# First stage: rows ahead of the filters' layers, the memory's values by feature, remainders on VectorE

### Which function is being tuned?

```python
mem_n = rms_norm(mem, mem_norm_g)                  # 256 rows of memory
u = rms_norm(h, mix_norm_g[0])
proj = u @ hy_w_in[0]                              # (1024, 2560)
main_in, cq = proj[..., :2304], proj[..., 2304:]
k_taps = hyena_filters(T, w1, b1, w2, b2, w3, freq)
# in hyena_filters:
h = sin(fr * (feats @ w1 + b1))
h = sin(fr * (h @ w2 + b2))
h = (h @ w3).reshape(L, 2, 2, 768)                 # then decay, norm, spectra
# in the cross attention of layers 0 and 1:
mk, mv = split(mem_n @ w_mem_kv[i], 2, axis=-1)    # keys and values, 256 features each
```

### What was edited?

The rows' loads and their work stand ahead of the filters' layers on every engine, and the second layer moves behind the first projection block on TensorE, behind the second on ScalarE. The interleaving with the spectra starts four steps later. The values blocks come first among the memory's blocks, are computed like the keys (by feature, 256 moving columns), evicted, turned by two transposes (`vt`), evicted again and stored. The remainders of the memory's weight blocks are taken by VectorE instead of GpSimd, with a semaphore of their own.

```diff
     first = [("hy", f, half, part) for f in range(20) for half in range(2) for part in range(2)]
-    first += [("turn", 8), ("turn", 9)] + [("kv", b) for b in range(8)]
+    first += [("turn", 8), ("turn", 9), ("kv", 0)]
+    for n in range(4):
+        first += [("kv", n + 1), ("vt", n)]
+    first += [("kv", n) for n in (5, 6, 7)]
...
+class SplitWeights(Weights):
+    def __init__(self, P, srcs, K, width, used, turn, **kw):
+        super().__init__(P, srcs, K, width, used, **kw)
+        self.turn, self.w_lo_v = turn, P.sem("w_lo_v")
+    def split(self, i):
+        return self.w_lo.at(i + 1) if i < self.turn else self.w_lo_v.at(i - self.turn + 1)
+    def load(self, e, i):
+        if i >= self.nraw:
+            e.wait_ge(*self.split(i - self.nraw))
+        e.dma_start(self.raw_of(i), self.srcs[i]).then_inc(*self.w_in[i % self.nraw].dma())
+    def lo(self, e, i):
+        if i < len(self.srcs):
+            o = self.block(i)
+            e.wait_ge(*self.w_hi.at(i + 1))
+            e.tensor_tensor(o.lo, self.raw_of(i), o.hi.bitcast(F32), ALU.subtract
+                            ).then_inc(*(self.w_lo if i < self.turn else self.w_lo_v).inc())
...
-    W = Weights(P, [wview(w_in)[:, :, c * 128:c * 128 + 128] for c in range(20)]
-                + [wview(w_kv[b // 4])[:, :, b % 4 * 128:b % 4 * 128 + 128] for b in range(8)], 8, 128,
-                lambda b: mm.at(2 * b + 2 if b < 20 else 21 + b), nraw=2)
+    kv_blocks = [(0, 256), (0, 384), (1, 256), (1, 384), (0, 0), (0, 128), (1, 0), (1, 128)]
+    schedule = front_schedule()
+    use = {s: 40 + i for i, s in enumerate(s for s in schedule if s[0] in ("kv", "vt"))}
+    W = SplitWeights(P, [wview(w_in)[:, :, c * 128:c * 128 + 128] for c in range(20)]
+                     + [wview(w_kv[l])[:, :, c:c + 128] for l, c in kv_blocks], 8, 128,
+                     lambda b: mm.at(2 * b + 2 if b < 20 else use["kv", b - 20] + 1), 20, nraw=2)
...
+        load_x(e, 0)
+        e.dma_start(grow[:], row_bc(g, D)).then_inc(*g_in.dma())
+        load_x(e, 1)
+        load_x(e, 2)
...
-        load_x(e, 0)
-        e.dma_start(grow[:], row_bc(g, D)).then_inc(*g_in.dma())
-        load_x(e, 1)
-        load_x(e, 2)
         W.load(e, 0)
+        load_x(e, 3)
         W.load(e, 1)
+        for t in range(4, 8):
+            load_x(e, t)
         load_w3(e, 0)
-        for t in range(3, 8):
-            load_x(e, t)
...
             if f == 0:
                 e.wait_ge(*u_lo.at(8 * half + 8))
-                e.wait_ge(*l_arg.at(2))
...
-    def kv_mm(e, b):
-        i, w = 40 + b, W.block(20 + b)
-        e.wait_ge(*W.w_lo.at(21 + b))
+    def kv_mm(e, n):
+        i, w = use["kv", n], W.block(20 + n)
+        e.wait_ge(*W.split(20 + n))
         e.wait_ge(*ev.at(i - 1))
-        if b == 0:
+        if n == 0:
             e.wait_ge(*u_lo.at(20))
-        for t in range(1 if b % 4 < 2 else 2):
-            for k in range(8):
-                if b % 4 < 2:
-                    m = mm3(e, ps[:, i % 2, 0:256], w[:, k, :], uT[:, k, 0:256], k == 0, k == 7)
-                else:
-                    m = mm3(e, ps[:, i % 2, t * 128:(t + 1) * 128], uT[:, k, t * 128:(t + 1) * 128], w[:, k, :], k == 0, k == 7)
+        for k in range(8):
+            m = mm3(e, ps[:, i % 2, 0:256], w[:, k, :], uT[:, k, 0:256], k == 0, k == 7)
         m.then_inc(*mm.inc())
-    def kv_a(e, b):
-        i, f = 40 + b, 20 + b
+    def kv_a(e, n):
+        i, f = use["kv", n], 20 + n
         e.wait_ge(*mm.at(i + 1))
         raw_free(e, f)
         e.activation(raw[f % 2][:, 0:256], ps[:, i % 2, 0:256], ACT.Copy).then_inc(*ev.inc())
         W.hi(e, f + 1)
-    def kv_store(e, b):
-        f, j = 20 + b, b % 4
-        e.wait_ge(*ev.at(41 + b))
-        if j < 2:
-            dst, src = mkD[b // 4, j * 128:(j + 1) * 128, :], raw[f % 2][:, 0:256]
+    def values_mm(e, n):
+        i = use["vt", n]
+        e.wait_ge(*ev.at(use["kv", n] + 1))
+        e.wait_ge(*ev.at(i - 1))
+        for t in range(2):
+            m = e.transpose(ps[:, i % 2, t * 128:(t + 1) * 128], raw[n % 2][:, t * 128:(t + 1) * 128], P.ident[:])
+        m.then_inc(*mm.inc())
+    def values_a(e, n):
+        i = use["vt", n]
+        e.wait_ge(*mm.at(i + 1))
+        e.activation(raw[n % 2][:, 512:768], ps[:, i % 2, 0:256], ACT.Copy).then_inc(*ev.inc())
+    def kv_store(e, n):
+        l, c = kv_blocks[n]
+        f = 20 + n
+        if n >= 4:
+            e.wait_ge(*ev.at(use["kv", n] + 1))
+            e.dma_start(mkD[l, c:c + 128, :], raw[f % 2][:, 0:256]).then_inc(*kv_out[f % 2].dma())
         else:
-            dst = mvD[b // 4].rearrange("(a p) n -> p a n", p=128)[:, :, (j - 2) * 128:(j - 1) * 128]
-            src = raw[f % 2][:, 0:256].rearrange("p (a n) -> p a n", a=2)
-        e.dma_start(dst, src).then_inc(*kv_out[f % 2].dma())
+            e.wait_ge(*ev.at(use["vt", n] + 1))
+            e.dma_start(mvD[l].rearrange("(a p) n -> p a n", p=128)[:, :, c - 256:c - 128],
+                        raw[f % 2][:, 512:768].rearrange("p (a n) -> p a n", a=2)).then_inc(*kv_out[f % 2].dma())
     def tensor(e):
-        layer_mm(e, 0)
         for t in range(3):
             turn_mm(e, t)
-        layer_mm(e, 1)
+        layer_mm(e, 0)
         for t in range(3, 8):
             turn_mm(e, t)
-        for s in schedule:
+        for n, s in enumerate(schedule):
+            if n == 4:
+                layer_mm(e, 1)
             if s[0] == "hy":
                 hy_mm(e, *s[1:])
...
     def vector(e):
         e.memset(ones[:], 1.0).then_inc(*init.inc())
+        for t in range(8):
+            scale(e, t)
+            if t:
+                turn_lo(e, t - 1)
+        turn_lo(e, 7)
         layer_v(e, 0)
-        for t in range(3):
-            scale(e, t)
-        turn_lo(e, 0)
-        layer_v(e, 1)
-        for t in range(3, 8):
-            scale(e, t)
-            turn_lo(e, t - 2)
-        h_split_lo(e)
-        turn_lo(e, 6)
-        turn_lo(e, 7)
         scale(e, 8)
         scale(e, 9)
+        layer_v(e, 1)
         for s in schedule:
             if s[0] == "hy" and s[2:] == (1, 1):
                 hy_v(e, s[1])
+                if s[1] == 1:
+                    h_split_lo(e)
+                if s[1] == 19:
+                    W.lo(e, 20)
...
+            elif s[0] == "kv":
+                W.lo(e, 21 + s[1])
     def scalar(e):
-        for t in range(3):
+        for t in range(8):
             stats(e, t)
+            if t:
+                turn_hi(e, t - 1)
+            if t == 3:
+                W.hi(e, 0)
+        turn_hi(e, 7)
         layer_a(e, 0)
-        turn_hi(e, 0)
-        for t in range(3, 8):
-            stats(e, t)
-            turn_hi(e, t - 2)
-            if t == 4:
-                layer_a(e, 1)
-                h_split_hi(e)
-                w3_split_hi(e, 0)
-                W.hi(e, 0)
-        turn_hi(e, 6)
-        turn_hi(e, 7)
         stats(e, 8)
         stats(e, 9)
+        w3_split_hi(e, 0)
         for s in schedule:
             if s[0] == "hy" and s[3] == 1:
                 hy_a(e, s[1], s[2])
+                if s[1:] == (1, 1, 1):
+                    layer_a(e, 1)
+                    h_split_hi(e)
...
     def gpsimd(e):
+        W.lo(e, 0)
         w3_split_lo(e, 0)
-        W.lo(e, 0)
         for s in schedule:
             if s[0] == "hy" and s[3] == 1:
                 if s[2] == 0:
-                    W.lo(e, s[1] + 1)
+                    if s[1] < 19:
+                        W.lo(e, s[1] + 1)
                 else:
                     hy_out(e, s[1])
...
-            elif s[0] == "kv":
-                W.lo(e, 21 + s[1])
+            elif s[0] == "kv" and s[1] >= 4:
+                kv_store(e, s[1])
+            elif s[0] == "vt":
                 kv_store(e, s[1])
     P.run(sync, tensor, vector, scalar, gpsimd)
```

More of the change, by code:

```diff
@@ L440, in phase_front @@
     init = P.sem("init")
-    W = Weights(P, [wview(w_in)[:, :, c * 128:c * 128 + 128] for c in range(20)]
-                + [wview(w_kv[b // 4])[:, :, b % 4 * 128:b % 4 * 128 + 128] for b in range(8)], 8, 128,
-                lambda b: mm.at(2 * b + 2 if b < 20 else 21 + b), nraw=2)
+    kv_blocks = [(0, 256), (0, 384), (1, 256), (1, 384), (0, 0), (0, 128), (1, 0), (1, 128)]
[4 more added lines that the diff above has]
+                     lambda b: mm.at(2 * b + 2 if b < 20 else use["kv", b - 20] + 1), 20, nraw=2)
     even, odd = (ps[:, i:i + 2, :].rearrange("p b (j n) -> p (b j) n", j=2) for i in (4, 6))
-    schedule = front_schedule()
     def load_x(e, t):
@@ L571, in layer_mm @@
         for half in range(2):
-            e.matmul(ps[0:64 * (i + 1), half, :], wt, src[:, half * 512:half * 512 + 512], start=True, stop=True
+            e.matmul(ps[0:64 * (i + 1), 2 + half, :], wt, src[:, half * 512:half * 512 + 512], start=True, stop=True
                      ).then_inc(*l_mm.inc())
@@ L579, in layer_v @@
             e.wait_ge(*l_mm.at(2 * i + half + 1))
```

(48 more changed lines are left out.)

### What does the profiler show before the change?

The page is one execution under the profiler, slowest core; times in us unless marked ns, Lnnn a source line. Parts: engine busy times, 40 slices in busy tenths (PEclk is TensorE's granted clock), DMA queues, the critical chain, the costliest instruction groups (busy, mean ns, idle before and its releaser), DMA issues. The chain is left out here.

```text
span 4876.0 us, 50815 instructions
## 1 busy us (share of the span) xinstructions
PE 3735.7 (77%) x19462; PEld 3175.7 (65%) x19462; DVE 3001.0 (62%) x4312; ACT 1874.8 (38%) x2611; POOL 913.2 (19%) x590
## 2 busy tenths in 40 slices
PE   7998676567899675886749996886765999756577
PEld 5787565457888574774648885674654988634466
DVE  5454498547778329997367775525864026578844
ACT  4122110425677214665137665424543222222222
POOL 2333222011111001000111110221112332233311
PEclk8998788888999787998879998898887999977789
DMA  4332322347999320001459998220033222133351
GB/s 133 100 111 84 133 74 75 126 167 252 346 354 352 112 68 26 10 10 36 150 186 348 351 350 277 69 76 13 20 124 100 94 85 100 64 130 108 112 189 44
DMA packets 363849, 677.47 MB, mean 139 GB/s; under 512 B 59287, under 2 KB 215191, under 8 KB 358488
## 3 DMA queue, kind: packets, MB, share of 16 engines
q1 hardware_dynamic: 334280, 565.41, 34.0%
q0 software_dynamic: 29328, 108.81, 6.7%
HBM read 551.59 MB, written 122.55 MB: 138 GB/s over the span
## 5 line engine op out<-in xcount | busy, mean ns | idle before, releaser
L1622 DVE TENSOR_TENSOR w_lo<-w_raw,w_hi 128x1536 fp32r<-128x1536 f32 (+1 forms) x344 | 642.9, 1904 | 206.3 <-ACT w_hi L1616 205.8
L1616 ACT ACTIVATE w_hi<-w_raw 128x1536 fp32r<-128x1536 f32 (+1 forms) x352 | 563.9, 1606 | 277.8 <-DMA w_raw<-in_exp_w_down 114.8
L185 PE MATMUL ps<-uT_hi,w_hi 128*128 128x512 f32 (+1 forms) x976 | 391.8, 401 | 19.7 <-POOL w_lo L370 17.2
L186 PE MATMUL ps<-uT_lo,w_hi 128*128 128x512 f32 (+1 forms) x976 | 384.8, 394 | 0.0
L187 PE MATMUL ps<-uT_hi,w_lo 128*128 128x512 f32 (+1 forms) x976 | 384.5, 394 | 0.0
L185 PE MATMUL ps<-w_hi,xT_hi 128*128 128x384 f32 x1024 | 351.4, 343 | 25.7 <-DVE xT_lo L1754 15.8
L187 PE MATMUL ps<-w_hi,xT_lo 128*128 128x384 f32 x1024 | 344.6, 337 | 0.0
L186 PE MATMUL ps<-w_lo,xT_hi 128*128 128x384 f32 x1024 | 344.6, 336 | 0.0
L185 PE MATMUL ps<-w_hi,uT_hi 128*128 128x256 f32 (+1 forms) x1024 | 295.6, 289 | 33.3 <-POOL w_lo L370 26.5
L185 PE MATMUL ps<-w_hi,y_hi 128*128 128x512 f32 x640 | 252.9, 395 | 82.1 <-DVE w_lo L370 82.1
L187 PE MATMUL ps<-w_hi,uT_lo 128*128 128x256 f32 (+1 forms) x1024 | 296.3, 289 | 0.0
(11 more groups left out here) (460 smaller groups left out, 9400.9 us busy)
## 6 DMA issues: line engine op xcount, KB each, us to landing
w_raw<-in_exp_w_gate SPq DMA_DIRECT2D x128, 768.0 KB, 8.5
w_raw<-in_exp_w_up SPq DMA_DIRECT2D x128, 768.0 KB, 5.9
w_raw<-in_exp_w_down SPq DMA_DIRECT2D x96, 1024.0 KB, 12.4
w_raw<-in_ssd_w_in SPq DMA_DIRECT2D x21, 1024.0 KB, 5.7
rows<-csD SPq DMA_DIRECT2D x8, 2048.0 KB, 14.5
KD<-kst POOLq DMA_DIRECT2D x12, 1024.0 KB, 4.2
K<-KD SPq DMA_DIRECT2D x12, 1024.0 KB, 4.8
y_raw<-yD SPq DMA_DIRECT2D x24, 512.0 KB, 8.8
```

The costliest lines, as they stand in the source:

```text
L185: e.matmul(out, a.hi, b.hi, start=start, stop=False)
L186: e.matmul(out, a.hi, b.lo, start=False, stop=False)
L1616: e.activation(wsp[n % NSPLIT].hi[:, 0:w], raw[n % NRAW][:, 0:w], ACT.Copy).then_inc(*w_hi.inc())
L1622: e.tensor_tensor(o.lo[:, 0:w], raw[n % NRAW][:, 0:w], o.hi[:, 0:w].bitcast(F32), ALU.subtract).then_inc(*done.inc())
```

### What were the times without the change?

| what | value |
|---|---|
| time, median of 3 runs | 4870.25 us (4869.03 to 4871.58) |
| the profiled execution: its time, its span | 4877.77 us, 4876.0 us |
| busy share of the span | PE 77%, DVE 62%, ACT 38%, POOL 19% |
| 25 to 50 us: PE busy, granted clock | 11.53 us of 25, 0.65 |
| 225 to 250 us: PE busy, granted clock | 25.00 us of 25, 1.00 |
| 450 to 475 us: PE busy, granted clock | 18.03 us of 25, 0.69 |
| 500 to 525 us: PE busy, granted clock | 22.96 us of 25, 0.66 |

### Did it help?

The kernel now needs 1.1% less time.

The changed kernel takes 4817.00 us, median of 4 runs (4811.71 to 4821.67), beside 4869.64 us before, median of 4 runs (4862.74 to 4871.58). The ratio is 0.9894, with a 95% interval from 0.9877 to 0.9911; by the medians the change gains 52.6 us.

The account below looks back on a forecast made before the run. TensorE was taken to bound the stage, with holes only at its two ends. The terms 10 + 15 + 14 - 8 = 31 us of gain gave 4839 us, between 4820 and 4856.

Parts of the forecast that it names:

- the head: Start of the first stage: first projection matmul near 36 us instead of 51.18, TensorE stopping again after block 0; 10 us saved.
- the values' halved number of matmuls: Memory's projections: 96 of 192 matmuls go, some 17 us on average; eight transposes give back 2; 15 us net.
- the remainders on VectorE: Weight blocks' remainders: VectorE's 1.28 us replaces GpSimd's 2.41; perhaps 2 us in each of seven blocks, 14 us.
- waits on the values' stores: Value blocks: each buffer comes free only when its store, behind the filters' sums on GpSimd, has landed; 8 us taken back.
- The 64 us: Stop after projection block 0: TensorE was expected to stand until about 55 us instead of 64.

Follow-up runs that it names:

- the head alone: Kernel before, with only the new order of loads, layers and rows, and two other PSUM banks for the filters' layers; 4848.91 us.
- the end alone: Changed kernel with the rows and filters' layers in the order of before; 4824.99 us, ratio 0.9923.

### Why was the prediction wrong?

It gave 31 us of gain as 10 for the earlier start (the head), 15 for the values' halved number of matmuls, 14 for the remainders on VectorE, less 8 for waits on the values' stores; it allowed nothing for the later stages and gave no reason for that. The direction was right, and each mechanism it named is there. Measured are 52.6 us: 41.1 in the first stage, read from one profiled execution of each kernel, and 11.5 behind it. "The end" below is the stretch of the first stage from a late step of the projections, the same in all kernels, to the next stage's first ScalarE instruction; counted over the same work it took 155.3 us before and 126.45 after, 28.8 less.

**The main cause is the halved number of matmuls in the memory's values, with the earlier start second.** With the values put back to 128 moving columns in two passes, and nothing else, the end of the first stage took 144.39 us instead of 126.45: 17.9 us, of 28.8 gained there. With the rows ahead of the filters' layers alone, the first stage ended 12.05 us earlier.

**The values, forecast 15 us (17 for the matmuls less 2 for the transposes) less 8 for the stores: this is the step that failed.** The price per matmul was right: 0.21 us between starts at the low clock for 128 and for 256 columns, so 96 fewer matmuls are 20 us at that clock. The average of 17 us was right at the clock of the kernel before, where the 192 matmuls of the four values blocks took 34.2 us, counted in each block from the first start to the last; half of that is 17. But with the form alone put back they took 38.1 us, most of them at the low clock, and the 96 of the changed kernel took 15.6: with values by row the end ran at a granted clock of 0.75, with values by feature at 0.85. And the deduction was too high: 8 us were taken back because a block's buffer comes free only when its store has landed, but in the changed kernel ScalarE waited only 4.2 us for these stores in all, 3.0 before the third block's eviction and 1.2 before the fifth. Net of these waits the piece is worth 17.9 us, not 7; with GpSimd's remainders on both sides it is 22.0.

The Trainium skill, "TensorE: Matmul & The Clock Gate", section "Back-to-back issue gap", gives N / 1.2 ns from one cold matmul to the next, for a matmul by itself, and says of its formula for the full clock that it comes out too short at small N because it leaves out the weight loads. An estimate by this formula is 107 ns at 128 columns and 213 at 256; by it, two passes of half the columns would cost no more than one. For these rounded float32 operands, each with a weight load of its own, the traces disagree at 128 columns: 0.21 us, the same as for 256, where the formula holds.

**The remainders, forecast 14 us: too high.** The forecast read a wait of 3.44 us before every block and took 2 us off in each of seven. Before, only four of the eight blocks had such a wait, 13.3 us in all; after, five have one, 13.0 us in all, since one of them contains the wait for a store. With the remainders back on GpSimd alone, the end took 131.18 us instead of 126.45, 4.7 us more, and these waits summed to 17.3 us; with the values also by row the move is worth 8.8 us. VectorE does one in 1.22 us where GpSimd took 2.41, so a split is 1.2 us shorter, not 2, and in the other blocks the remainder is ready while TensorE is on the spectra.

That the errors in these two terms, 11 us too low and 9 too high, nearly cancel is luck. Together the two were forecast at 21 us; undone one at a time they are worth 17.9 and 4.7, undone together 26.7, so some 4 us belong to neither alone.

**The head, forecast 10 us: about right.** The first projection started at 36.76 us (forecast: near 36) instead of 51.18, and most of those 14 us were kept, although TensorE stopped after the first block as forecast: until 57.55 us, where 55 was forecast. The 64 us that the forecast set against it is when ScalarE evicted before; TensorE went on at 68.17 us there, so the stop ended 10.6 us earlier. What stood before the second block's remainder was ScalarE's list (6.80 us of waiting for VectorE's arguments of the first sine, the sine, the memory rows' statistics, the filters' weights) and 2 us of the filters' remainder on GpSimd.

**The order of the steps was not priced.** Alone it is worth 2 us of the end, within what the clock makes of the same instructions: with the rows and the filters' layers in their old places, the end of the changed kernel took 122.89 us instead of 126.45.

**The rest lies outside the first stage and is not explained.** It took both misses to leave the range: the forecast's 31 us with these 11.5 would have made about 4827 us, and 41 us without them about 4829, each inside it. The 11.5 us fall in later stages whose instructions are the same. Taking each kernel's median less the length of its profiled first stage leaves 4319 us for before in the runs beside the change (4316 in the later runs), 4307.5 for the change, 4310 with the head alone, 4310 with the end alone, 4311 with GpSimd's remainders, 4317.5 with values by row and 4317 with values by row and GpSimd's remainders. Each part alone shows some 6 us of it; but the last two kernels, which also contain the head, show none, and the profiled executions order the same kernels otherwise (4325 before, 4310 after, 4306 with values by row). Between the profiled executions the 15 us from before to after are spread over several stages, 4.9 and 3.3 in the two stages of experts (`phase_moe`) and 4.4 in the last but one (`phase_ssd`), and with values by row the first of these is shorter still (748.4 us before, 743.5 after, 738.6 with values by row). Runs of one kernel lie up to 18 us apart (4854.27 to 4872.54 us before), so this fits scatter. Part of it may also belong to first stages that were not profiled: the same instructions in the middle of this stage took 4.7 us less in two other kernels than in the profiled execution of the changed one, which was the slowest of its four. No run isolates it: whether part of it belongs to the change stays open.

### What carries over to other kernels?

For rounded float32 operands as narrow as these, count matmuls, not columns, and read the price from start to start at the clock of that stretch: widening 128 columns to 256 took the values' matmuls from 34.2 us to 15.6, and the transposes added behind cost 1.5. A wait that will move to another engine is worth only what is exposed after the move; look at which blocks have other work in front of them before multiplying by their number. And compare a stage by stretches between equal steps: the time at which the stage ended would have said that the remainders' move was worth nothing (508.86 us with it undone, 509.46 with it), when a luckier clock in the middle had paid for it.

### What was not expected of the hardware?

The same pause of TensorE is followed by half the clock in one execution and by the full clock in another. In the middle of the first stage TensorE waits for VectorE's sums of the filters with no matmul for some 2.8 us. In the changed kernel, by windows (columns as above: PE, PEld, DVE, ACT, POOL, granted clock, DMA share, GB/s):

```profile
190.00:192.00 2.00, 0.00 (x0) 0.00 (x0) 1.97 (x5) 0.63 (x1) 0.72 (x2) 1.00 0.61 198
192.00:194.00 2.00, 1.32 (x3) 1.15 (x4) 0.62 (x1) 1.34 (x2) 1.76 (x3) 0.50 1.03 288
...
196.00:198.00 2.00, 2.00 (x7) 1.55 (x6) 0.00 (x0) 0.00 (x0) 2.00 (x1) 0.50 0.00 0
198.00:200.00 2.00, 2.00 (x9) 1.64 (x8) 0.00 (x0) 0.55 (x2) 0.09 (x1) 0.80 0.29 80
```

And in the kernel with the remainders back on GpSimd, which has the same instructions up to there:

```profile
190.00:192.00 2.00, 0.00 (x0) 0.00 (x0) 1.95 (x4) 0.63 (x1) 1.11 (x2) 1.00 0.93 289
192.00:194.00 2.00, 1.97 (x9) 1.76 (x10) 0.00 (x0) 1.99 (x4) 1.77 (x3) 1.00 1.06 311
194.00:196.00 2.00, 2.00 (x11) 1.74 (x10) 0.00 (x0) 1.23 (x3) 1.16 (x2) 1.00 0.72 186
```

The pause is the same 2.83 us in both, only 0.65 us earlier in the second kernel (TensorE resumes at 192.03 us instead of 192.68). There the clock stays at 2.4 GHz; in the first it is 1.2 GHz for some 7 us. All five kernels with the new order of the steps have this pause, 2.80 to 2.84 us long: behind it the clock was at the low level in three of them, for 6.8, 3.4 and 3.4 us, and not at all in two. A second pause, of 1.9 us, was followed by another 3.4 us at the low level in the changed kernel (from 321.7 us) and by none in the other four. With both stretches the two middle parts took 248.2 us, without them 243.5: 4.7 us between executions of the same instructions, as much as one of the pieces of this change is worth. What decides it, no run shows.

A VectorE operation also stretched while GpSimd worked. In the changed kernel one argument step of the second sine layer (128 x 1024) took 2.50 us beside GpSimd's remainder of the second block (55.17 to 57.50 us), and the next step of that form, with GpSimd idle, 0.69 us:

```profile
55.55 2.50 DVE L378 TENSOR_SCALAR SD<-SD 128x1024 f32<-128x1024 f32 x1
58.09 0.69 DVE L380 TENSOR_SCALAR SD<-SD 128x1024 f32<-128x1024 f32 x1
```

That GpSimd is the cause is not shown; no run leaves its operation out.
